# A kernel of two transformer blocks: two value projections and the even mixer's output projection by seven quarter products

### Which function is being tuned?

```python
def mixer_inputs(h, w_in, gate_bias, rope):          # called for hc (context) and hx (latents)
    rq, rk, rv, rg, mq, mk, mv, mo, mg, bg_ret, bg_ml = (h @ w for w in jnp.split(w_in, offsets, axis=-1))
    ...
def even_mixer(h_lat, h_ctx, w_in, sink, ...):
    ...
    y_lat = jnp.concatenate([o_lat, s_lat], axis=-1) @ w_out
    y_ctx = jnp.concatenate([o_ctx, s_ctx], axis=-1) @ w_out
...
x_lat = x_lat + m_lat[2] * y_lat
h_lat = rms_norm_2(x_lat, norm2_g[layer]) * (1 + m_lat[4]) + m_lat[3]
x_lat = x_lat + m_lat[5] * expert_choice_ffn(h_lat, router_w[layer], ...)      # the same for the context
```

### What does the change do?

- `rv`, `mv`, `eo0` and `eo1` join the list `SEVEN`. Each is made by seven products instead of eight quarters' worth.
- The loads and PE's order change: `rv` and `mv` come ahead of `rk` and `mk`. `first_gates` stands between `rv`'s first two products and its other five.
- POOL sums the weight quarters of `rv` and `mv` ahead of its first rotary product, and of `eo0` and `eo1` behind `ea_o7`, since the sums lie where that attention's transposed weights lie.
- DVE makes the activation sums for `rv` and `mv` behind its gate copy and ahead of `a4`; the additions of `rv` and `mv` stand among the gate rows. For `eo` DVE sums quarters of `e_cat` behind the attention, and every partial sum of `eo0` and `eo1` is added at once to `xT` and `cT` (`quarter_added`). `router_scaled` goes from ahead of the first job to behind the first partial sum.
- ACT copies `rv`'s first partial sum ahead of the gate rows, the second and third behind the first exponent; `mv`'s behind the second exponent.
- The router's rounds: two lie between `eo1`'s first two products and its other five, two behind it.

```diff
-    for n, mods in (("rk", "a4 a5"), ("rv", "a6 a7 a8"), ("mk", "a9 a10 a11"), ("mv", "c4 c5 c6"),
+    for n, mods in (("rv", "a4 a5"), ("mv", "a6 a7 a8"), ("rk", "a9 a10 a11"), ("mk", "c4 c5 c6"),
...
-        SEVEN = ("eq", "ew", "eu")
+        SEVEN = ("rv", "mv", "eq", "ew", "eu", "eo0", "eo1")
...
+        def seven_inputs(name):
+
+            if name in ("rv", "mv"):
+                return [[hctx[:, 0:4], hctx[:, 4:8]], [hlat[:, 0:4], hlat[:, 4:8]]], first_sum, 0
+            if name in ("eq", "ew", "eu"):
+                return [[hctx[:, 0:4], hctx[:, 4:8]], [hlat[:, 0:4], hlat[:, 4:8]]], act_sum, 4
+            return [[e_cat[:, 4:8, N * s:N * s + N], e_cat[:, 0:4, N * s:N * s + N]] for s in (1, 0)], out_sum, 8
...
+            def seven_ended(name):
+
+                i = SEVEN.index(name)
...
+                eng.wait_ge(flag("activations_summed"), base + 2)
+                eng.wait_ge(flag("weights_summed"), 4 * i + 2)
+                eng.wait_ge(flag("part_copied"), 3 * i + 1)
+                quarter_product(name, f"{name}_a", s2, sums[1], False, False).then_inc(flag("part_pe"), 1)
...
+                quarter_product(name, f"{name}_c", s1, sums[0], True, False).then_inc(flag("part_pe"), 1)
+                eng.wait_ge(flag("activations_summed"), base + 4)
+                eng.wait_ge(flag("weights_summed"), 4 * i + 3)
+                eng.wait_ge(flag("part_copied"), 3 * i + 2)
+                quarter_product(name, f"{name}_a", s3, w[0][1], False, False).then_inc(flag("part_pe"), 1)
+                eng.wait_ge(flag("part_copied"), 3 * i + 3)
+                quarter_product(name, f"{name}_c", s4, w[1][1], False, True).then_inc(*jobs.fills(f"{name}_c"))
+                eng.wait_ge(flag("weights_summed"), 4 * i + 4)
+                eng.wait_ge(flag("part_added"), i + 1)
+                quarter_product(name, f"{name}_a", a[1][1], w[0][0], False, True).then_inc(*jobs.fills(f"{name}_a"))
...
-            for n in ("rk", "rv", "mk", "mv"):
+            seven_begun("rv")
+            first_gates()
+            seven_ended("rv")
+            seven_begun("mv")
+            seven_ended("mv")
+            for n in ("rk", "mk"):
...
+            seven_begun("eo0")
+            seven_ended("eo0")
+            seven_begun("eo1")
+            routing_bias(0, (0, 1))
+            routing_round(0, (1, 0), 0, 2)
+            routing_round(0, (1, 0), 1, 2)
+            seven_ended("eo1")
+            routing_round(0, (1, 0), 3, 2)
+            routing_awaited(0, 3)
+            routing_round(0, (1, 0), 2, 2)
...
+            parts_copied("rv", 0, 1)
             eng.wait_ge(*jobs.is_filled("gate_parts0"))
...
                 if s == 1:
                     A(rC[0:64, :], rG[0:64, :], ACT.Exp, bias=neg_mc[0:64, :]).then_inc(*act.raises("row_exp"))
+                    parts_copied("rv", 1)
...
+            seven_last("rv", ACT.Copy)
+            parts_copied("mv")
+            seven_last("mv", ACT.Copy)
...
             V.tensor_copy(mg_part[1], jobs.bank("gate_parts1")[:, 0:N]).then_inc(*dve.frees("gate_parts1"))
+            for h, hv in (("h1_0", "h1_0_v"), ("h1_1", "h1_1_v")):
+                eng.wait_ge(flag(h), 4)
+                eng.wait_ge(flag(hv), 4)
+            activations_summed(first_sum, 0)
+            first_added("rv")
 
             mod_sum("a", 4)
...
-            router_scaled(0, (0, 1))
...
+            TT(o1, a21, a22, ALU.add).then_inc(*dve.raises("activations_summed"))
+            eng.wait_ge(*dve.last)
+            TT(o2, o1, a11, ALU.subtract).then_inc(*dve.raises("activations_summed"))
...
+            def quarters_added(name, between):
+
+                i = SEVEN.index(name)
+                eng.wait_ge(flag("part_pe"), 4 * i + 1)
+                quarter_added(name, 0, 0, "a").then_inc(*dve.raises("part_copied"))
+                between()
+                eng.wait_ge(*jobs.is_filled(f"{name}_x"))
+                eng.wait_ge(*dve.last)
+                quarter_added(name, 0, 0, "x").then_inc(*dve.frees(f"{name}_x"))
+                eng.wait_ge(flag("part_pe"), 4 * i + 2)
+                quarter_added(name, 0, 1, "a").then_inc(*dve.raises("part_copied"))
...
+            def rest_of_sums():
+
+                TT(o3, a11, a21, ALU.subtract).then_inc(*dve.raises("activations_summed"))
+                eng.wait_ge(flag("activations_summed"), 10)
+                TT(o4, a12, o2, ALU.subtract).then_inc(*dve.raises("activations_summed"))
+                router_scaled(0, (0, 1))
+
+            quarters_added("eo0", rest_of_sums)
+            quarters_added("eo1", lambda: router_biased(0, (0, 1)))
...
+            eng.wait_ge(*jobs.is_filled("ea_o7"))
+            weights_summed("eo0")
+            fourth_summed("eo0")
+            weights_summed("eo1")
+            fourth_summed("eo1")
```

More of the change, by code:

```diff
@@ L743, in project, with quarter_product @@
                 return ins
+            def quarter_product(name, job, a, b, first, last):
+                o = jobs.bank(job)
+                for j in range(2):
+                    for k in range(4):
+                        lhs, rhs = (a, b) if name in ("rv", "mv", "ew") else (b, a)
+                        if name == "rv" and first and j == 0:
+                            scaled("h1_1", k if last is False else 4 + k)
+                        ins = mm(o[:, N * j:N * j + N], lhs[:, k, P * j:P * j + P], rhs[:, k, :],
+                                 start=first and j + k == 0, stop=last and k == 3, skip_group_check=True)
+                return ins
@@ L789, in _ @@
                     o = jobs.bank(job)
[L790 to L794, removed]
+                    project(token_major(o, 1, c, w)).then_inc(*jobs.fills(job))
+                if n == "rk":
                     eng.wait_ge(flag("source_rows"), 1)
@@ L1022, in even_kv @@
                 return k_ins, v_ins
[L1024 to L1042, removed]
@@ L1753, in _, with parts_copied, seven_last @@
             affine(0, 0, 0, 0, "h1_0")
+            def parts_copied(name, first=0, last=3):
+                i = SEVEN.index(name)
+                d = seven_homes(name)
+                for n in range(first, last):
+                    home, part = ((d[0][0], "a"), (d[0][1], "a"), (d[1][1], "c"))[n]
+                    eng.wait_ge(flag("part_pe"), 4 * i + n + 1)
+                    A(home, two_tiles(jobs.bank(f"{name}_{part}"), name), ACT.Copy).then_inc(flag("part_copied"), 1)
+            def seven_last(name, how):
+                job = f"{name}_a"
+                eng.wait_ge(*jobs.is_filled(job))
+                A(seven_homes(name)[1][0], two_tiles(jobs.bank(job), name), how).then_inc(*act.frees(job))
+            parts_copied("rv", 0, 1)
             eng.wait_ge(*jobs.is_filled("gate_parts0"))
@@ L1957, in _ @@
             scale_shift("e1", 0, 1, 0, 0, "h3_0")
-            def parts_copied(name, first=0, last=3):
-                i = SEVEN.index(name)
-                d = seven_homes(name)
-                for n in range(first, last):
-                    home, part = ((d[0][0], "a"), (d[0][1], "a"), (d[1][1], "c"))[n]
-                    eng.wait_ge(flag("part_pe"), 4 * i + n + 1)
-                    A(home, two_tiles(jobs.bank(f"{name}_{part}")), ACT.Copy).then_inc(flag("part_copied"), 1)
-            def seven_last(name, how):
-                job = f"{name}_a"
-                eng.wait_ge(*jobs.is_filled(job))
-                A(seven_homes(name)[1][0], two_tiles(jobs.bank(job)), how).then_inc(*act.frees(job))
             parts_copied("eq", 0, 1)
```

260 lines of the change are left out of this document (131 added, 129 removed).

### Where does the old version spend its time?

The page is one execution under the profiler, slowest core; times in us unless marked ns, Lnnn a source line. Parts: engine busy times, 40 slices in busy tenths (PEclk is TensorE's granted clock), DMA queues, the critical chain, the costliest instruction groups (busy, mean ns, idle before and its releaser), DMA issues.

```text
span 1913.5 us, 24230 instructions
## 1 busy us (share of the span) xinstructions
PE 1703.5 (89%) x10372; PEld 1091.1 (57%) x10372; DVE 672.4 (35%) x1400; ACT 340.7 (18%) x721; POOL 102.7 (5%) x94
## 2 busy tenths in 40 slices
PE   8999999999999999989998888989999765665787
PEld 5557688888888865444433333347777333332454
DVE  3875455587853266122111111262233000000013
ACT  3302240100101254121111112022232000000101
POOL 0001121000010400000000000000140000000000
PEclk9999999999999999999999999999999888888899
DMA  9688445777654042169999999993346999999995
GB/s 398 248 328 346 161 188 206 283 292 291 270 211 153 1 197 107 61 280 402 427 427 428 428 427 428 427 420 141 132 170 239 427 426 429 426 427 427 426 428 240
DMA packets 45034, 582.39 MB, mean 304 GB/s; under 512 B 4992, under 2 KB 5888, under 8 KB 9216
## 3 DMA queue, kind: packets, MB, share of 16 engines
q1 hardware_dynamic: 44928, 580.85, 73.7%
HBM read 579.78 MB, written 1.05 MB: 304 GB/s over the span
## 4 chain that ended last, share of the span: by engine, by line
PE 63%; DMA 32%; DVE 3%; ACT 1%; issue 1%; SPq 0%; DVEq 0%; POOL 0%; ACTq 0%
PE banks L742 37%; DMA ring<-in_experts_dram 30%; PE banks L1368 8%; PE banks L1420 4%; PE banks L1030 3%; PE banks L1230 3%; DMA ring<-in_weights_dram 1%; PE banks L1108 1%; PE banks L727 1%; PE banks L663 1%; PE banks L1131 1%; PE banks L654 1%; DVE small L2643 1%; PE banks L1518 0%; PE banks L1333 0%
## 5 line engine op out<-in xcount | busy, mean ns | idle before, releaser
L1368 PE MATMUL banks<-ring,arena 128*32 128x256 f32 (+1 forms) x2928 | 372.6, 505 | 122.4 <-DMA ring<-in_experts_dram 122.3
L742 PE MATMUL banks<-hT,ring 128*128 128x256 f32 x1680 | 367.0, 379 | 3.0 <-ACT hT L1735 1.8
L742 PEld LDWEIGHTS banks<-hT,ring 128*128 128x128 f32 x1680 | 318.0, 190 | 50.6 <-issue 5.5
L1368 PEld LDWEIGHTS banks<-ring,arena 128*32 128x32 f32 (+1 forms) x2928 | 139.8, 130 | 335.6 <-issue 188.1
L2211 DVE SCALAR_TENSOR_TENSOR ring<-ring 128x1024 f32<-128x1024 f32 x192 | 238.5, 1242 | 42.8 <-DMA ring<-in_weights_dram 34.5
L1420 PE MATMUL banks<-ring,arena 128*32 128x256 f32 (+1 forms) x1504 | 180.2, 486 | 37.4 <-DMA ring<-in_experts_dram 37.4
L2904 DVE TENSOR_TENSOR arena<-arena,banks 128x512 f32<-128x512 f32 (+1 forms) x32 | 17.7, 554 | 455.5 <-PE banks L1368 455.5
L742 PE MATMUL banks<-arena,ring 128*128 128x256 f32 (+2 forms) x720 | 150.5, 370 | 3.7 <-POOL arena L3042 1.6
L1420 PEld LDWEIGHTS banks<-ring,arena 128*32 128x32 f32 (+1 forms) x1504 | 68.2, 126 | 133.9 <-issue 84.1
L742 PEld LDWEIGHTS banks<-arena,ring 128*128 128x128 f32 (+1 forms) x720 | 130.9, 188 | 23.4 <-POOL arena L3042 2.0
L742 PE MATMUL banks<-ring,hT 128*128 128x512 f32 (+1 forms) x320 | 120.0, 534 | 1.6 <-ACT hT L1728 1.6
(11 more groups left out here) (369 smaller groups left out, 1441.6 us busy)
## 6 DMA issues: line engine op xcount, KB each, us to landing
ring<-in_experts_dram SPq DMA_DIRECT2D x183, 2048.0 KB, 30.5
ring<-in_weights_dram SPq DMA_DIRECT2D x73, 2048.0 KB, 10.3
ring<-in_weights_dram SPq DMA_DIRECT2D x8, 1408.0 KB, 6.5
arena<-in_experts_dram SPq DMA_DIRECT2D x2, 2048.0 KB, 8.0
ring<-in_experts_dram SPq DMA_DIRECT2D x8, 512.0 KB, 29.4
arena<-in_experts_dram SPq DMA_DIRECT2D x3, 1024.0 KB, 10.3
ring<-in_weights_dram SPq DMA_DIRECT2D x2, 1152.0 KB, 26.3
cT<-in_ctx_dram SPq DMA_DIRECT2D x2, 1024.0 KB, 9.4
```

The source lines that it names most:

```text
L742: ins = mm(dst, a, b, start=(i == 0), stop=(i == len(terms) - 1))
L1368: ins = mm(banks[M * q:M * q + M, which, at:at + part.shape[1]], xc[:, 4 * half + k, :], part, start=(half == 0 and k == 0), stop=(half == ...
```

### How fast was the old version?

| | us |
|---|---|
| timed runs | 1911.75, 1915.66, 1911.85; median 1911.85 |
| profiled execution | 1915.29, its span 1913.5 |
| PE busy in the span | 1703.5 (89%) |
| DVE, ACT, POOL busy | 672.4, 340.7, 102.7 |
| chain that ended last: PE, DMA, DVE | 63%, 32%, 3% |

### What did the forecast say?

PE was taken to bound the kernel through the first mixer, then the expert loads, so PE delays count in full. Mixer +12.7 and output projection -3.1 gave +9.6 on 1911.85: 1921.4 us, rounded to 1921, range 1912.5 to 1927.

### What happened to the run time?

Slower: a run takes 0.58% more time than it did.

The changed kernel takes 1924.78 us (median of four runs, 1923.89 to 1925.36) against 1912.68 (four runs, 1911.75 to 1915.66): a ratio of 1.0058, interval 1.0046 to 1.0069. It is slower by 12.1 us where +9.6 and 1921 were forecast.

What follows compares the result with a forecast made beforehand.

Steps and rivals of the forecast that it cites:

- wait at mv: First mixer, value block mv: DVE and ACT work makes copies late and POOL can hold a DVE step; 3.5 us (1.2 to 3.5).
- mk's weights: First mixer, key block mk: its load waits for DVE's sum of a7 and lands 1 us late (0 to 3).
- tail of the output projection: Before the router's product: a routing round beside the fillers covers the wait for DVE's residual and ACT's square; -0.7 us.
- rival C: Mk 3 late, clock also falls after the output projection's wait, mv's first copies meet POOL twice: +14, 1926; chance 0.12.
- the chain of four engines: First mixer, rv: PE waits 11.7 us for ACT's second copy, behind the exponent that needs DVE, which POOL's sums hold up.
- the port at h1: First mixer: POOL's sums for rv slow DVE's scalings of h1, making rv's third product 1.8 us late instead of 1.1.
- the clock in the output projection: Possible lower PE clock behind the output projection's waits: these cost 4.5 us together, 6 if the clock falls too.
- the base: The kernel before, whole run: median of three timed runs, 1911.85 us, to which the summed difference of +9.6 was added.
- the chances: Whole time: faster by over 0.2% (3.8 us) 0.10, the same 0.17, slower 0.73; the forecast itself 0.61.
- B: First mixer: ACT's second copy of rv isn't late, so 11.7 and 1.6 fall away: -3.7, 1908.2; chance 0.07.
- D: First mixer's loss doesn't reach the end, something behind waits for weights anyway: -3.1, 1908.8; chance 0.03.
- A: Mixer and output projection: the port costs nothing, POOL is held instead of DVE: +2.1, 1914.0; chance 0.17.

Runs made afterwards that it cites:

- all_three: Changed kernel with rv's and mv's copies and additions moved into idle time and the router's scaling behind eo0's second partial sum: 1902.80 us, ratio 0.9943.
- the second time: The changed kernel run and profiled again, unaltered: ratio 1.0065 to the kernel before.
- a4_later: Changed kernel with DVE's modulation sum a4 behind the first gate rows instead of ahead of them: 1922.75 us, ratio 1.0055.
- port_apart: Changed kernel with POOL's sums for rv held back until DVE has scaled h1: ratio 1.0070 to the kernel before.
- mixer_only: Changed kernel with the output projection as before, rv and mv still by seven products: ratio 1.0089 to the kernel before.
- wait_filled: Changed kernel with PE multiplying constants in its waits ahead of rv's fifth and mv's third product: 1925.4 us, ratio 1.0062.

### Why was the prediction right, and where it was off?

The forecast was +9.6 with the loss in the mixer by ACT's late copy, and that is what happened. By its own steps:

| step | predicted | measured |
|---|---|---|
| columns saved in the mixer | 6.9 | 6.5 (`all_three`, from rv's third product on: 97.57 against 104.09 before from 48.03) |
| gates to rv's third product | 1.8 | 1.5 (start at 49.56 instead of 48.1), 0.50 of it a wait at the gates and 0.41 for the sum |
| wait for ACT's copy of rv | 11.7 | 11.78; gone with the copies and additions of rv in another place |
| lower clock behind it | 1.6 (0 to 2) | 1.56; 2.07 the second time; for both waits together 1.6 to 5.8, and 0.2 with the waits filled |
| wait at mv | 3.5 | 3.05 |
| mk's weights | 1 (0 to 3) | 0.36 |
| mixer, with the columns saved | +12.7 | +12.40 |
| tail of the output projection | -0.7 | 0 |
| its waits | 1.4 and 3.1 | 0.68 and 2.76 |
| lower clock there | 0 (rival C) | 1.76; 0.07 the second time |
| output projection, with the columns | -3.1 | -1.35; -3.02 the second time |

**Right: the chain of four engines.** 47.3 + 5.4 + 15.1 put the end of the exponent at 67.8, and it ended at 67.9. Part of that closeness is luck: the gate copy ended at 47.1, the new work took 5.3 and the way to the exponent 15.5. The mixer's sum is close for a like reason: fewer columns saved than counted, and shorter waits at rv's third product, at mv and at mk. The measured steps come to +11.8; the other 0.6 of the 12.40 lies in small pieces, as the run-out of the last records ahead of each wait. The saved columns and the wait belong to the same edit, and `all_three` shows that the one can be had without the other: the place of the copies on ACT, moved together with DVE's additions, was the cause. `a4_later` shows the chain's slope, 5.75 for 5.3.

**Off in size: the port at h1.** 0.7 of the 1.8 was put down to it, and the collision was read rightly (10.97 for the eight scalings). But the gate copy ended at 47.1 instead of 47.3, 0.5 later than before, and `port_apart` shows that the collision at the scalings costs 0.2 there and that avoiding it costs 1.1 elsewhere. The port's real price lay further back, where the forecast had it too: at the second gate rows (2.72 for a scan that took 0.74 before, so 2.0 of mv's 3.05, where 2.2 were counted) and at the output projection's sums.

**Off: the tail.** I let the fillers cover both DVE's residual and ACT's square. The square's 0.40 is gone, but PE now waits 0.55 for DVE's copy of the router's sums.

**Off: the clock in the output projection.** I gave it 0 in the forecast and had it in rival C only. It is 1.76 in one profile and 0.07 in another of the same kernel, so neither value is right as a constant; the range should have carried it inside the forecast.

**Off: the base.** 1911.85 was the median of three runs; with 14 or 16 runs before stands at 1913.0 to 1913.2. That is 1.2 of the 3.8 by which 1924.8 lies above 1921. The clock's 1.76 can't be counted on top: the second profile has 0.07 there and comes from an execution just as long. So the other 2.6 stay open, and the interval of the ratio, 2 us to either side, covers most of them.

**Off: the chances.** The prediction calls 3.8 us about the least that can be told and puts B and D under faster, though its own prices for them, -3.7 and -3.1, lie within it. By these prices the 0.10 belonged to the same.

**The rivals.** A (the port costs nothing) is refuted by DVE's rows; its trigger, DVE's earlier issue, was there. B (the copy isn't late) needed another order on ACT, which the experiments made. C had the clock right in one profile of two, and mk wrong; by the time alone 1924.8 is nearer to its 1926 than to 1921, by the steps it is the forecast's. D (the loss doesn't reach the end) is refuted by `mixer_only`. A span that differs by 9.2 where the windows give 11.05 isn't D at work: the distance is still 10.93 at 1896 us of the kernel before, and 1.7 goes at a last product near the end that ran 5.38 before and 3.69 after at the same work (5.38 again in the changed kernel's second profile).

### What carries over to other kernels?

A product in fewer banks turns copies that were free into waits: for every partial sum, ask what stands ahead of its copy on the copying engine, and put the copy into that engine's idle time before counting the saved columns. Then look at the next block, because the engine that sums its weights starts sooner too and may run into the very chain that the copy waits for. And compare small edits by windows as well as by times: here a lower clock behind a wait, 0 to 3 us each, is as large as the effects in question.

### What was not expected of the hardware?

Behind the same wait with the same code the same 32 records took 8.63 and 9.14 us in two executions of one kernel, and 10.02 and 10.06 in two others; the same 16 records in the output projection took 5.38 and 3.69. The Trainium skill, TensorE: Matmul & The Clock Gate, section Part 1: The HAM clock gate, says that the number of slow multiplications at a kernel's start differs from run to run; these rows show the like in the middle of one. With PE busy in the wait (`wait_filled`) the records behind it took 7.17. DVE's scan, a step of 0.68 with two inputs, is held by a POOL sum as fully (2.72) as an addition is (2.65).
